# A ninth Strassen pair in each MLP layer, and one head square moved behind a step's exponentials

**Profiler page.** The page is one execution under the profiler, slowest core; times in us unless marked ns, Lnnn a source line. Parts: engine busy times, 40 slices in busy tenths (PEclk is TensorE's granted clock), DMA queues, the critical chain, the costliest instruction groups (busy, mean ns, idle before and its releaser), DMA issues.

```text
span 787.1 us, 10773 instructions
## 1 busy us (share of the span) xinstructions
PE 779.5 (99%) x4102; PEld 650.1 (83%) x4102; DVE 636.7 (81%) x865; ACT 468.6 (60%) x665; POOL 115.6 (15%) x136
## 2 busy tenths in 40 slices
PE   8999999999999999999999999999999999999998
PEld 7998978778878778888888888887777888888886
DVE  6657998677695767578999999888865899999996
ACT  6645656654755565375656665648764656656661
POOL 0510300001120510060000000078920100000000
PEclk9999999999999999999999999999999999999999
DMA  9961454347746643836556466262354464564621
GB/s 341 355 211 41 161 166 156 109 159 282 262 142 231 202 147 108 320 105 217 177 199 213 164 215 214 84 208 79 108 214 161 161 214 160 214 213 162 214 107 55
DMA packets 51667, 142.70 MB, mean 181 GB/s; under 512 B 2928, under 2 KB 21504, under 8 KB 43296
## 3 DMA queue, kind: packets, MB, share of 16 engines
q1 hardware_dynamic: 49552, 135.08, 49.1%
q0 software_dynamic: 1776, 6.84, 2.5%
q10 hardware_dynamic: 288, 0.10, 0.0%
HBM read 140.95 MB, written 1.05 MB: 180 GB/s over the span
## 4 chain that ended last, share of the span: by engine, by line
PE 95%; DVE 2%; DMA 1%; ACT 1%; issue 1%; SPq 0%; ACTq 0%; DVEq 0%
PE bank L1889 40%; PE bank L2343 18%; PE bank L2296 13%; PE bank L2300 7%; PE bank L2063 2%; PE bank L2265 2%; PE bank L2131 2%; PE bank L1978 2%; PE bank L1912 1%; PE bank L1945 1%; PE bank L2105 1%; PE bank L2031 1%; PE bank L2271 1%; DVE w_lo L1241 1%; DMA raw<-in_w_in_moba 1%
## 5 line engine op out<-in xcount | busy, mean ns | idle before, releaser
L1889 PE MATMUL bank<-w_hi,a_both 128*128 128x512 f32 (+2 forms) x720 | 226.3, 384 | 0.2
L1241 DVE TENSOR_TENSOR w_lo<-raw,w_hi 128x2048 fp32r<-128x2048 f32 (+2 forms) x73 | 165.3, 2266 | 37.8 <-ACT w_hi L733 36.1
L733 ACT ACTIVATE w_hi<-raw 128x2048 fp32r<-128x2048 f32 (+2 forms) x73 | 137.3, 1881 | 33.4 <-PE bank L1889 12.2
L1889 PEld LDWEIGHTS bank<-w_hi,a_both 128*128 128x128 f32 x720 | 134.7, 188 | 22.4 <-issue 2.0
L2296 PE MATMUL bank<-a_both,w_hi 128*128 128x512 f32 x448 | 149.1, 394 | 0.0
L1889 PE MATMUL bank<-w_lo,a_both 128*128 128x512 f32 (+2 forms) x360 | 136.0, 378 | 0.0
L2300 PEld LDWEIGHTS bank<-a_both,w_lo 128*128 128x128 f32 x448 | 84.4, 188 | 16.7
L2300 PE MATMUL bank<-a_both,w_lo 128*128 128x256 f32 x448 | 88.7, 280 | 0.0
L1095 ACT ACTIVATE memkv<-bank 128x512 f32<-128x512 f32 x64 | 37.8, 595 | 79.7 <-PE bank L2296 72.5
L1241 DVE TENSOR_TENSOR w_lo<-m,w_hi 128x2048 fp32r<-128x2048 f32 (+2 forms) x34 | 75.0, 2207 | 9.2 <-ACT w_hi L733 6.8
L2296 PEld LDWEIGHTS bank<-a_both,w_hi 128*128 128x128 f32 x448 | 76.1, 188 | 4.2
(11 more groups left out here) (273 smaller groups left out, 1300.5 us busy)
## 6 DMA issues: line engine op xcount, KB each, us to landing
m<-in_w_ff SPq DMA_DIRECT2D x32, 1024.0 KB, 4.9
raw<-in_w_ff SPq DMA_DIRECT2D x32, 1024.0 KB, 4.9
raw<-in_w_merge SPq DMA_DIRECT2D x8, 1024.0 KB, 5.1
raw<-in_w_out SPq DMA_DIRECT2D x8, 1024.0 KB, 5.1
raw<-in_w_in_moba SPq DMA_DIRECT2D x16, 512.0 KB, 4.6
m<-in_w_in SPq DMA_DIRECT2D x6, 880.0 KB, 9.2
raw<-in_w_mem_kv SPq DMA_DIRECT2D x4, 1024.0 KB, 5.2
raw<-in_w_ple_gate SPq DMA_DIRECT2D x4, 1024.0 KB, 5.1
```

Source lines behind the costliest of these rows:

```text
L733: act.activation(w_hi[:, slot, 0:n], landing[land][:, 0:n], ACT.Copy).then_inc(hi_ready, 1)
L1241: dve.tensor_tensor(w_lo[:, v % RING, 0:n], landing[land_slot(v)][:, 0:n], w_hi[:, v % RING, 0:n].bitcast(F32), ALU.subtract).then_inc(lo_ ...
L1889: ins = pe.matmul(banks[t][:, 0:n], xa[:, kt, ts], wa[:, slot, w], start=(first[t] if isinstance(first, tuple) else first) and k == 0 and ...
```

**Old kernel.**

| what | value |
|---|---|
| median of 3 runs | 789.32 us (788.26 to 789.94) |
| the profiled execution | 788.95 us, span 787.1 us |
| granted TensorE clock, whole span | 1.00 |
| TensorE (PE) busy | 779.5 us (99%), 4102 matmuls |
| VectorE (DVE) busy | 636.7 us (81%) |
| ScalarE (ACT) busy | 468.6 us (60%) |
| GpSimd (POOL) busy | 115.6 us (15%) |
| chain that ended last | PE 95%, DVE 2%, the rest 3% |

**Computes.**

```python
def second_block(x, mem, ...):
    for i in range(2):
        u = rms_norm(x, g_mix[i])
        ...                                   # mixer: pooling (i = 0), block attention (i = 1)
        q = apply_rope(rms_norm(heads(q), q_gain), cos, sin)     # sums of squares per head
        ...
        x = x + jnp.concatenate([tok, mo], axis=-1) @ w_out[i]
        u = rms_norm(x, g_mlp[i])
        x = x + jnp.square(jax.nn.relu(u @ w_ff1[i])) @ w_ff2[i]  # 1024 -> 4096 -> 1024
    return x
```

**Modification.**

`SUMS` has nine pairs of a layer instead of eight. In the order (0,0), (0,1), (1,0), ... (6,1), with S for Strassen and p for plain, the pairs go from `p p p S S p S S p S S p S S` to `p p S S p S S p S S p S S S`. In the first step of the last attention run the square of q1 on ScalarE goes from before the step to behind both exponentials, and its reduction on VectorE from behind the maxima to behind the normalisation of the first head.

```diff
-SUMS = ((2, 3, 5, 6), (1, 3, 4, 6))
+SUMS = ((1, 3, 4, 6), (1, 2, 4, 5, 6))
...
 # ScalarE, last_step(n)
                 exps(n, (1,))
+                if n == RUN3[0]:
+                    head_squares("q1", B_MOBA)
                 if n - 1 in RUN3:
                     copy_pt(n - 1)
...
 # ScalarE, before the run
             head_squares("q0", B_MOBA)
-            head_squares("q1", B_MOBA)
             for n in steps_of(RUN3):
...
 # VectorE, last_step(n)
                 maxima(n)
-                for squares_ in SQUARES_AT.get(n - 1, ()) if n > RUN3[0] else (("q0", B_MOBA), ("q1", B_MOBA)):
+                for squares_ in SQUARES_AT.get(n - 1, ()) if n > RUN3[0] else (("q0", B_MOBA),):
                     head_squares(*squares_)
...
                     normalise(n, (0,))
                     factor_for_act(n)
+                if n == RUN3[0]:
+                    head_squares("q1", B_MOBA)
```

**Outcome.** The edit hardly moved the run time (+0.5%).

The changed kernel takes 792.43 us (792.04 to 793.01, 6 runs) against 788.7 us of the kernel before: ratio 1.005, 95% interval 1.004 to 1.006, so 3.7 us slower. The profiled execution has a span of 791.2 us at a granted clock of 1.0.

What follows compares the result with a forecast made beforehand. The prediction took VectorE's chain of Strassen sums to bound the MLPs, making TensorE wait. Two layers at 1.7 us less 1.44 us for the square gave +2.0 us: 791.2 us, range 788.4 to 793.2.

Steps and rivals of the forecast that it cites:

- The direction: Whole kernel: slower, as TensorE has to wait for VectorE's sums in the MLPs; 791.2 us, chance of slower 0.48.
- The square's move: Last attention run, first step: with the square behind the exponentials, TensorE's 1.44 us wait before the second step's logits goes.
- the cost per layer: MLP of each layer: TensorE net 1.2 us later, some 0.5 more if VectorE waits for ScalarE's copies; 1.7 us.
- VectorE's chain: Layer 1 MLP: sums from 633.84 take 132.8 us, so the last are ready at 766.7 us at the earliest.
- The chain view's start of the last products: End of layer 1, kernel before: the last pair's products started at 765.45 us, ahead of the new order's last sums.
- Layer 0: MLP of layer 0: assumed to cost the same as layer 1, 1.7 us.
- Strongest way to the other side: MLPs: VectorE's chain shorter or earlier, TensorE unstalled, 1.44 + 1.36 us gained, 786.5 us; chance of faster 0.17.

**Why the prediction was right, and where it was too small.**

**The direction was right, and for the reason given.** A pair is the down products of one piece of the MLP's hidden values, made plainly with eight products or, as a Strassen pair, with seven, for which VectorE first makes sums of tiles. The prediction said that a Strassen pair more would save TensorE 0.68 us per layer and cost VectorE more than it had to spare, so that TensorE, which didn't wait before, would. It said +1.9 us on 789.32; measured were +3.7 us (792.43 against 788.7). The main cause: in the MLPs a round of two Strassen pairs and a plain one takes 32.02 us on VectorE against 31.8 us on TensorE, so VectorE's lead, the time by which the sums are ready ahead of their products, is never built up again: in layer 1 of the kernel before it falls from 1.74 us at the first two Strassen pairs in a row to 1.07 at the last. The change asks for two things that need it, a first Strassen pair one turn earlier and a third one in a row (12.3 us of VectorE's time against 10.4 of TensorE's). In the changed kernel the lead is down to 0.6 us at the second Strassen pair already and stays no smaller than that, so TensorE goes at VectorE's pace from there. With half of one VectorE operation taken out of each Strassen turn (1.06 us less, 2.28 to 1.22) and nothing else changed on TensorE and ScalarE, the kernel took 785.95 us and TensorE had no wait left in the MLPs. That is 6.5 us less than the changed kernel, for some 19 us of VectorE's work (644.9 to 625.5 us busy).

VectorE's durations agree with the Trainium skill, "VectorE: DVE Perf Modes", in the section on the TRN2 errata, which gives a fp32 `tensor_tensor` add of N columns (N + 151)/0.96 ns, so 2291 ns for 2048 and 691 ns for 512: the trace has 2.28 to 2.29 us and 0.68 to 0.69 us, for additions and subtractions alike.

**The cost divides between both parts of the new order.** With the earlier start but no third pair in a row, eight Strassen pairs a layer, the kernel took 789.45 us; with three in a row but no earlier start 790.1 us; with neither, the square's move alone, 787.19 us. So the one costs 2.3 us and the other 2.9 us, over both layers, and the two pairs of products saved give back 1.36 of it: 787.19 + 2.3 + 2.9 - 1.4 = 791.0 us; the other 1.4 us to 792.43 come from the two together, as the third pair in a row meets a lead that the earlier start has already used. The traces bear this out: without the earlier start the lead was 1.3 us ahead of the third pair and 0.6 us at it, so it took up 0.7 us in each layer; in the changed kernel it was 0.6 us at both and took up nothing.

**The square's move: right.** The prediction took the 1.44 us that TensorE stood before the second step's logits, because the first step's exponentials were queued behind a square that waited 2.65 us for VectorE. In the traces the attention part gives 1.53 us, and that move alone took the kernel to 787.19 us, ratio 0.9985 (0.9976 to 0.9994).

**The step that was mis-sized is the cost per layer.** The sum had 1.2 us net per layer plus 0.5, taken from no row, for VectorE waiting for ScalarE's copies at the layer's start, 1.7; the traces show 2.75 us in layer 0 and 2.40 in layer 1.
- VectorE's chain was right to 0.2 us: 133.05 us from the first sums of layer 1 to the last, forecast 132.8; against the start of the layer it began another 0.2 us later than forecast. The trace shows no wait of VectorE for ScalarE's copies in it.
- What failed is that TensorE would wait at the products for their sums. It waited earlier, at the hidden columns (the products that make new hidden values), until ScalarE had copied the old ones out of their bank, and these copies stood behind VectorE's work (0.62 and 0.84 us in the last two pairs of layer 1); behind the second wait 2.87 us of columns came first, so the last products started at 769.30 us, 0.6 us after their sums were ready (768.69).
- The chain view's start of the last products in the kernel before, 765.45, was taken as their start; the timeline has the first of those matmuls at 765.28, another 0.2 us. With it the sum for layer 1 closes: 1.2 forecast, 0.2 each for the chain's length, its start and this reading, 0.6 for the columns, together 2.4 us.
- Layer 0 was taken to be like layer 1, and costs 0.35 us more. The difference is there by the second Strassen pair (0.78 us waited against 0.43): VectorE had the layer's first sums ready 1.82 us ahead of their products, against 2.18 in layer 1.

**Strongest way to the other side:** a TensorE that never waits, 786.5 us. That is what the kernel does when VectorE has 1.06 us less per Strassen turn: 785.95 us.

**What to carry to other kernels.**

When an engine that works ahead is as full as the one that it serves, its lead is a stock: sum both engines' work over the repeating round, then look at how much lead is left at the end of a run of costly turns, and only put a costlier turn where the round has slack to build the lead up again. Ask also which instruction of the served engine meets the delay first: here not the products that need the sums, but the columns ahead of them, through a third engine's queue. And a small wait in front of a chain of exponentials can be worth more than a scheme that saves matmuls: moving one square gave 1.3 us, two Strassen pairs took 5.

**What was not expected.**

Putting one 0.6 us copy on ScalarE ahead of a 1.9 us split, with no work added, made the kernel 20 us slower (792.43 to 812.24 us): the copy waited 2.25 us for TensorE, and VectorE waited 2.28 us for what stood behind it, in eight turns 17.6 us. The 99% busy share of TensorE was the same in the kernels of 785.95, 788.7 and 792.43 us.
